# Wide products on zeros between the products of a two-stream RWKV recurrence, and inner products moved into its last level

## What was changed

It has four parts, all in phase B. A tile of 512 zeros in fp16 is set once. `keep_clock(n)` issues n products of the fp16 identity with these zeros into the second bank of pA; nothing reads the result, and later products overwrite it. They stand before the key sums, the rates, the decay sums and the norm spread of every tile but the first, before and behind the last group's first inverse, and in the last level. The order of some waits follows, since the dummies need pA to be free. Second, for tiles without outputs, the inner products stand whole in the last level, behind the slots (4,0), (4,1) and (4,2), four heads each, where half stood behind (4,2) and half in `between`. Third, what they need stands earlier on each engine: states, their sum, the scaling, and the values. Fourth, `solve` streams 128 columns per head but the last, of which the upper 64 are overwritten by the next head's product or not read.

```diff
--- before.py
+++ after.py
@@ -455,6 +455,7 @@
         pmap, pscale = m.sb("pmap", [P, 2, P]), m.sb("pscale", [P, 2])
         cnt0, cnt1 = m.sb("cnt0", [P, 2, P]), m.sb("cnt1", [P, 2, P])
         pace = m.sb("pace", [P, H])
+        zeros = m.sb("zeros", [P, 512], F16)
         mhalf, gneps = m.sb("mhalf", [P, H]), m.sb("gneps", [P, H])
 
         fm = m.sb("fm", [P, NSH, P])
@@ -891,7 +892,7 @@
                         decays(t + 1, ep, 1.0, "ep")
                     if (l, g) == (3, 0):
                         decays(t + 1, em, -1.0, "em")
-                    if (l, g) == (4, 0):
+                    if (l, g) == ((4, 2) if outputs else (3, 1)):
                         values(t + 1)
                 if q >= 0 and (l, g) == (1, 1):
                     take(q, 1, "u", "us")
@@ -1144,13 +1145,13 @@
                         rated(t + 1)
                     if (l, g) == (4, 2):
                         decayed(t + 1)
-                if q >= 0 and not outputs and (l, g) == (3, 0):
+                if q >= 0 and not outputs and (l, g) == (2, 2):
                     take_state(q)
                 if outputs and (l, g) == (3, 1):
                     norm_mean(q)
                 if outputs and (l, g) == (4, 1):
                     take_state(q)
-                if t <= NT and (l, g) == ((4, 2) if outputs else (4, 1)):
+                if t <= NT and (l, g) == ((4, 2) if outputs else (3, 1)):
                     scale_state(t)
                 if outputs and (l, g) == (4, 2):
                     norm_var(q)
@@ -1196,6 +1197,7 @@
             dve.memset(tw[64:P], 0.0).then_inc(S["zeroed"], 1)
             dve.wait_ge(S["zeroed"], done(3))
             dve.memset(tw[64:65], 1.0).then_inc(S["zeroed"], 1)
+            dve.memset(zeros[:], 0.0).then_inc(S["zeroed"], 1)
             dve.wait_ge(S["hb"], done(3))
             sums(0)
             log_decay(0)
@@ -1234,11 +1236,17 @@
                     ins = pe.transpose(dst_of(b), src_of(b), ident[:] if tok_out else ident[0:n, 0:n])
                 ins.then_inc(S[sem], 1)
 
+            def keep_clock(n):
+
+                for _ in range(n):
+                    pe.matmul(pA[:, 1], ident16[:], zeros[:], start=True, stop=True)
+
             def key_sums(t):
 
                 n = size(t)
+                pe.wait_ge(S["am"], done(step0(t) - 1))
+                keep_clock(2 if t else 0)
                 pe.wait_ge(S["sq"], done(t))
-                pe.wait_ge(S["am"], done(step0(t) - 1))
                 for b in range(RB):
                     mm = pe.matmul(pA[0:n, 0, 384 + 2 * b:386 + 2 * b], sq[:, b, 0:n], hsel[:], start=True, stop=True)
                 mm.then_inc(S["ss"], 1)
@@ -1254,6 +1262,7 @@
             def rates(t):
                 n = size(t)
                 pe.wait_ge(S["tz"], done(t))
+                keep_clock(1 if t else 0)
                 for b in range(RB):
                     mm = pe.matmul(blk(pA, b, n), wiclr[64:P, b * P:b * P + P], fm[64:P, 18, 0:n], start=True, stop=True)
                 mm.then_inc(S["a"], 1)
@@ -1271,8 +1281,9 @@
             def spread_norms(t):
 
                 n = size(t)
+                pe.wait_ge(S["em"], done(t))
+                keep_clock(2 if t else 0)
                 pe.wait_ge(S["rb"], done(t))
-                pe.wait_ge(S["em"], done(t))
                 turn6(lambda b: blk(pA, b, n), lambda b: be[:].rearrange("p b t -> p (b t)")[0:n, b * P:b * P + P], n, "rt", False)
 
             def values(t):
@@ -1459,7 +1470,8 @@
                     pe.wait_ge(S["bonc"], done(fx(q + 1)))
                 pe.wait_ge(S["ttf"], done(3 * q + 2))
                 for k in hs:
-                    mm = pe.matmul(pdh(pD, k, n), tt[0:n, k, 0:n], xu[0:n, 0, hc(k)], start=True, stop=True)
+                    w, c = HD if k == H - 1 else 2 * HD, (k % 6) * HD
+                    mm = pe.matmul(pD[0:n, k // 6, c:c + w], tt[0:n, k, 0:n], xu[0:n, 0, k * HD:k * HD + w], start=True, stop=True)
                     if k == H - 1:
                         mm.then_inc(S["u"], 1)
 
@@ -1537,15 +1549,22 @@
                     if (l, g) == (4, 2):
                         gate(q)
                 else:
+                    if q >= 0 and (l, g) == (1, 2):
+                        states(q, range(0, 3))
                     if q >= 0 and (l, g) == (2, 0):
-                        states(q, range(0, 3))
-                    if q >= 0 and (l, g) == (2, 2):
                         states(q, range(3, RB))
-                    if (l, g) == (3, 2):
+                    if (l, g) == (3, 0):
                         values(t + 1)
+                    if (l, g) == (4, 0):
+                        inner_waits(t)
+                        inner(t, range(0, 4))
+                    if (l, g) == (4, 1):
+                        inner(t, range(4, 8))
+                        if ahead:
+                            pe.wait_ge(S["kn"], done(t + 1))
+                            keep_clock(2)
                     if (l, g) == (4, 2):
-                        inner_waits(t)
-                        inner(t, range(0, 6))
+                        inner(t, range(8, H))
 
             def between(t):
 
@@ -1559,8 +1578,6 @@
                 if joins(t):
                     join(t, 1)
                     join(t, 2)
-                if not outputs and t <= NT:
-                    inner(t, range(6, H))
                 if t <= NT:
                     residual(t, 0)
                     residual(t, 1)
@@ -1584,10 +1601,13 @@
                     kept_keys(t + 1)
                     first_inverse(t + 1, 1)
                     kept_rates(t + 1)
+                    pe.wait_ge(S["am"], done(step0(t + 1) + steps(t + 1) - 1))
+                    keep_clock(2)
                     first_inverse(t + 1, 2)
+                    keep_clock(2)
 
             pe.wait_ge(first_in, landed(NFIRST - 1))
-            pe.wait_ge(S["zeroed"], done(4))
+            pe.wait_ge(S["zeroed"], done(5))
             pe.wait_ge(S["hb"], done(3))
             key_sums(0)
             decay_in(0)
```

## The computation

```python
x  = x + RMSNorm(merged @ w_out);  x = x + RMSNorm(SwiGLU(RMSNorm(x)))          # the block's frame
proj = RMSNorm(x) @ w_in                      # r|k|v|decay|iclr|gate (token-shifted), pooling, 2 gates
log_w = -softplus(-(decay_bias + tanh(xw) @ w_decay_up)) - 0.5
decay = exp(-exp(log_w));  a = sigmoid(iclr_bias + xa @ w_iclr_up);  g = sigmoid(xg) @ w_gate_up
kk = k * k_k / max(norm(k * k_k), 1e-12);  k = k * (1 + (a - 1) * k_a)          # per head
def step(s, inp):                             # s: (head, value, key), scan over the positions
    r_t, w_t, k_t, v_t, kk_t, a_t = inp
    sa = einsum('bhvk,bhk->bhv', s, -kk_t)
    s = s * w_t + sa[..., None] * (kk_t * a_t) + v_t[..., None] * k_t
    return s, einsum('bhvk,bhk->bhv', s, r_t)
o = (GroupNorm(o) + sum(r * k * r_k) * v) * g
merged = sigmoid(gA) * (o @ w_branch_rwkv) + sigmoid(gB) * (pooled @ w_branch_pool)
```

## Where the time went without the edit

| | us |
|---|---|
| median of 3 runs | 1846.94 (1833.24, 1846.94, 1882.40) |
| the profiled execution | 1835.69 |
| its span on the slowest core (core 2) | 1833.8 (all cores: 1801.9 to 1833.8) |
| TensorE busy with products / weight loads | 1531.5 (84%) / 1403.9 (77%) |
| VectorE, ScalarE, GpSimd busy | 864.2, 607.1, 375.4 |
| mean granted TensorE clock, by core | 0.800 to 0.818 |

### Its profile

The page is one execution under the profiler, slowest core; times in us unless marked ns, Lnnn a source line. Parts: engine busy times, 40 slices in busy tenths (PEclk is TensorE's granted clock), DMA queues, the critical chain, the costliest instruction groups (busy, mean ns, idle before and its releaser), DMA issues. The chain is left out here.

```text
span 1833.8 us, 38770 instructions; the slowest of 8 cores (1801.9 to 1833.8 us)
## 1 busy us (share of the span) xinstructions
PE 1531.5 (84%) x16505; PEld 1403.9 (77%) x16505; DVE 864.2 (47%) x1888; ACT 607.1 (33%) x1099; POOL 375.4 (20%) x297
## 2 busy tenths in 40 slices
PE   6899999995588888878887878887778764889997
PEld 6899999994477777767777767776657643879997
DVE  5655556951543334343445443444353222766752
ACT  4211102231244434344434443343333101544441
POOL 2000001741212222222232321222213221010001
PEclk9999999997557767688878776677876555989998
DMA  5422112543000000000000000010100013735560
GB/s 174 149 78 78 63 44 70 182 149 110 20 20 20 5 17 20 21 20 2 21 20 20 21 21 1 20 30 2 30 3 1 24 29 125 244 115 182 186 208 33
DMA packets 87945, 118.19 MB, mean 64 GB/s; under 512 B 15392, under 2 KB 71328, under 8 KB 87648
## 3 DMA queue, kind: packets, MB, share of 16 engines
q1 hardware_dynamic: 87776, 115.71, 19.9%
HBM read 94.92 MB, written 20.77 MB: 63 GB/s over the span
## 5 line engine op out<-in xcount | busy, mean ns | idle before, releaser
L63 PE MATMUL a_pp<-a_xh,a_wh 128*128 128x384 f32 (+2 forms) x824 | 265.5, 322 | 14.2 <-DVE a_wl L182 12.1
L64 PE MATMUL a_pp<-a_xl,a_wh 128*128 128x384 f32 (+2 forms) x824 | 263.9, 320 | 0.0
L65 PE MATMUL a_pp<-a_xh,a_wl 128*128 128x384 f32 (+2 forms) x824 | 263.9, 320 | 0.0
L865 ACT ACTIVATE b_inv<-b_pC 128x512 f16<-128x512 f32 (+1 forms) x195 | 115.5, 592 | 292.3 <-PE b_pC L1381 291.7
L63 PEld LDWEIGHTS a_pp<-a_xh,a_wh 128*128 128x128 f32 x824 | 160.8, 195 | 15.0 <-issue 12.0
L64 PEld LDWEIGHTS a_pp<-a_xl,a_wh 128*128 128x128 f32 x824 | 160.6, 195 | 0.0
L65 PEld LDWEIGHTS a_pp<-a_xh,a_wl 128*128 128x128 f32 x824 | 160.5, 195 | 0.0
L1052 DVE TENSOR_TENSOR b_x<-b_pB,b_lvl 128x256 f16<-128x256 f32 (+1 forms) x246 | 98.3, 414 | 106.4 <-PE b_pB L1368 105.4
L1380 PE MATMUL b_pC<-b_x,b_inv 64*64 64x64 f16 (+1 forms) x1944 | 113.1, 211 | 37.1 <-DVE b_x L1052 37.1
L1380 PEld LDWEIGHTS b_pC<-b_x,b_inv 64*64 64x64 f16 (+1 forms) x1944 | 88.0, 122 | 68.8 <-DVE b_x L1052 40.3
L1368 PE MATMUL b_pB<-b_inv,b_ph 64*64 64x64 f16 (+1 forms) x1944 | 81.5, 211 | 60.7 <-DVE b_x L1052 37.2
(11 more groups left out here) (255 smaller groups left out, 3782.7 us busy)
## 6 DMA issues: line engine op xcount, KB each, us to landing
c_wraw<-in_w_ffn_in SPq DMA_DIRECT2D x44, 512.0 KB, 4.3
a_wraw<-in_w_in SPq DMA_DIRECT2D x38, 512.0 KB, 4.5
b_fm<-s_fm SPq DMA_DIRECT2D x14, 832.0 KB, 5.5
c_wraw<-in_w_ffn_out SPq DMA_DIRECT2D x16, 704.0 KB, 4.4
s_fm<-a_out SPq DMA_DIRECT2D x52, 192.0 KB, 1.9
a_xraw<-in_xT SPq DMA_DIRECT2D x16, 384.0 KB, 6.0
s_fm<-a_out SPq DMA_DIRECT2D x33, 128.0 KB, 1.7
c_wraw<-in_w_branch SPq DMA_DIRECT2D x8, 512.0 KB, 10.0
```

Source lines behind the costliest of these rows:

```text
L63: pe.matmul(out, lhs[0], rhs[0], start=first, stop=False)
L64: pe.matmul(out, lhs[0], rhs[1], start=False, stop=False)
L65: return pe.matmul(out, lhs[1], rhs[0], start=False, stop=last)
L865: act.activation(inv64[0:n, g, :, :, 0:min(n, HB)], second64(l, g)[0:n, :, :, 0:min(n, HB)], ACT.Copy).then_inc(S["tc"], 1)
```

## Expected

The prediction took TensorE's time at its low clock level as the bound. Regular tiles fall from 57.2 to 46.0 us (134 us over twelve); with other tiles, 165.5 us off 1835.7 gives 1670 us, range 1632 to 1740.

## Timing with the edit

Change in run time: -8.0%.

The changed kernel takes 1693.71 us in the median of 4 runs (1682.49 to 1699.22), beside 1846.71 us for the one before: ratio 0.920, interval 0.910 to 0.930. The forecast was 1670 us, range 1632 to 1740. The profiled execution took 1682.49 us; its slowest core is core 6 (span 1680.6, all cores 1654.4 to 1680.6), and the granted clock by core is 0.892 to 0.908, where it was 0.800 to 0.818.

The account below looks back on a forecast made before the run.

Parts of the forecast that it names:

- the short one surviving: Regular tiles: one low-clock stretch of 3.4 us is expected to remain per tile, adding 1.5 us.
- The price of a low microsecond: Regular tiles: each microsecond of TensorE at its low clock level lengthens the tile by 0.42 us.
- rival B: Dummies: zero products against an identity do not count as work, clock stays as before; 1875 us, at worst 1918; chance 0.06.
- Rival A: From the last level on: the long low stretch stays, costing 5.7 instead of 1.5 us per tile; 1729 us; chance 0.18.
- moving the inner products: Last level: inner products fill TensorE waits of 1.42 and 1.14 us, gaining 2.1 us per tile.
- The dummies' price: Each tile: 12 zero products, partly covered by waits, cost 1.1 us, ends 0 and 2.6.
- The wide solve: Solve: streaming 128 instead of 64 columns is covered by the weight load; cost 0.1 us, neglected.
- Earlier states, values and state update: State products move up two slots into a 1.67 us wait, the 1.18 us wait goes; gain 1.0 us per tile.
- The full-clock tile of before: Regular tile of the kernel before, carried to no time at the low clock level: 46.0 us.
- waits that come back: Regular tile: at full clock TensorE no longer hides masked copies and roundings; adds 0.5 us, ends 0 and 1.
- C: Dense work: a clock cap between the two levels, say at 0.8, gives 1786 us; chance 0.03.
- D: Last level, slot (4,0): inner products wait for the scaled state; slower than 1872 us only above 14 us per tile; chance 0.01.

Follow-up runs that it names:

- number 3: Changed kernel with the dummies streaming random decay weights cast to fp16 in place of zeros: 1695.7 us, ratio 0.923.
- number 4: Changed kernel with only the inner products back in their old places, dummies and all else kept: 1744.6 us, ratio 0.949.
- number 5: Changed kernel without dummies and with the inner products back in their old places; wide solve and earlier states kept: 1780.6 us, ratio 0.971.
- number 8: Two kernels measured again on one chip: changed kernel without dummies 1681.7 us, ratio 0.916; changed kernel itself 1695.0 us, ratio 0.923.

## Afterwards

### Why the prediction came out as it did

**What held.** The time (1693.7 us by 1670, inside the range), what bounds the kernel (the time at the low level), the long stretch gone and the short one surviving (forecast 1.5 us per tile, measured 3.2 x 0.42 = 1.4), the regular tile (46.0 forecast; 46.3 in the mean, 46.5 on the slowest core) and its clock (0.93 or more; 0.96). That the time held is in part luck: the dummies were given a part that the order has, and the change contained both. VectorE's wait for the state products is no longer among its listed waits. The price of a low microsecond, 0.42 us, is the slope of the changed kernel, but it was worked out from two tiles of the kernel before, whose 96 tiles give 0.35.

**The step that failed: what keeps the clock up.** The prediction gave the dummies that part: its rival B, in which they don't count, kept the clock of before. Rival A came closer, since it let the waits ahead of the long stretch be filled above all by inner products, but no sum asked what the order would do to the clock without dummies. The runs show that the order with the wide solve alone takes the mean low time to 5.0 us, and the dummies take it on to 3.2. Rival B's premise is refuted as well (numbers 3, 4 and 5), but its conclusion would not have followed from it. For moving the inner products the sum had the waits that they fill, 2.1 us per tile. The size is near (1.9 us at no low time without dummies, 45.1 to 43.2, and 1.3 with them, 46.3 to 45.0), though the waits were not: they fill 0.84 us (number 4). And 21.0 - 5.0 = 16 us less at the low level, about 6 us per tile, belong to the same edit.

**The dummies' price.** Forecast 1.1 us per tile with ends 0 and 2.6 (the 0.4 us of the pair in the last level stood in the term of the inner products); measured 45.0 - 43.2 = 1.8 at no low time and 2.1 at equal clock. The pair behind the last first inverse found its cover (0.79 to 0.25 us of wait); the wait of 0.31 us behind the key sums is 0.31 us in the changed kernel too, and the idle time of a tile shrank by 0.54 us in all. At 0.42 us for each, the 1.8 us less at the low level save 0.8 us. That is why leaving them out is a gain: 1.3 us in the mean tile.

**The wide solve.** "0.1 us, neglected" is right for its own duration and wrong as a whole: with the inner products in their old place it is worth 47 us, through the clock. The term was not asked for what it does to the clock, the one thing that the rest of the prediction turned on.

**Earlier states, values and state update.** Forecast 1.0 us per tile. The mean tile with only this part is 1.1 us shorter, 1.4 at no low time. The size is right, the way only in part: the wait of 1.18 us went, but the wait of 1.67 us, into which the state products were to fall, is still 1.67 us.

**The full-clock tile of before.** 46.0 us was carried from three tiles of one core; over all 96 it is 47.1. So the tile at no low time was forecast as 46.0 - 1.0 - 2.1 + 1.1 + 0.5 = 44.5 us, and the table gives 47.1 - 1.4 (states) - 0.6 (wide solve) - 1.9 (inner products) + 1.8 (dummies) = 45.0. The errors nearly cancel: the start was 1.1 us too low and the dummies 0.7; against them stand the 0.5 us for waits that come back, which the table does not need, and larger gains of the states and the wide solve.

**The stretches, on the slowest cores.** Regular tiles 686.5 - 557.9 = 128.6 us gained (forecast 134), the tile ahead of them 9.2 (12), the next two 8.1 and 7.7 (8 and 9.5), the last stretch -4.3 (+2): it has 162.4 us on this core, 158.1 before. Together 149.3 of 165.5 us; the rest of the program gives 4. That is the distance between 1670 and the profiled 1682.5 us. The other 11 us up to the median are spread between executions. The prediction left them out because fewer falls of the clock should mean less spread; but the median stands 11 us above the profiled execution as it did before, and the slowest core of one execution of number 8 has 47.8 us in eleven of its twelve regular tiles, where a quiet one has 44.9 to 46.5 in most.

**The rivals.** A did not come: of the 90 low stretches in the regular tiles of the 8 cores 89 are 3.4 us long and one 6.8. C did not: the clock is 1.00 over a whole tile and 0.96 over twelve. The Trainium skill (TensorE: Matmul & The Clock Gate, "Part 1: The HAM clock gate") says that operands of zeros don't set off the cap between the two levels; with data in the dummies (number 3) the trace shows none either. By that same rule core 0 could not test the cap, as the prediction let it do, since it streams zeros. Core 7 of the kernel before, which has a token at every position, can, and the same stretch has 1.00 on cores 4, 5 and 6:

```profile
250.00:300.00 50.00, 48.98 (x384) 48.78 (x383) 29.00 (x91) 7.95 (x11) 0.85 (x1) 1.00 0.23 71
```

D did not: no wait of TensorE is ended by the scaled state.

**Open.** By what the inner products hold the clock, by standing ahead of the fall or by no longer standing behind it; why some cores keep a rhythm of 47.8 us while others, with the same instructions, keep 44.4; what made 13 tiles of the 64-column solve stay low for over 20 us; whether four dummies per tile (1670.5 us) are better than none (1674.3 and 1681.7), which these intervals don't tell; and whether the last stretch, near 160 us and mostly at the low level, can be brought up. The best version is the changed kernel without dummies, or with these four: about 1670 to 1682 us.

### What to carry to other kernels

Where TensorE's clock swings, first move real products ahead of the place where it falls, and only then think of dummies: the same inner products, moved by a few slots, were worth some 100 us, and 190 zero products on top cost about 1%, because four fifths of their time was on the path. Where the real products could not be moved, the dummies were worth 36 us. A term that is nothing by its own duration (a wider product under its weight load) can still be worth 47 us by what it does to the clock, so each edit is costed twice, by its duration and by what it may do to the time at the low level. And when parts act on the same fall their effects don't add: each is to be tried first alone and then as the last one added, before it gets a share of the gain.
